# Eleven state copies moved to the end of GpSimd's list in a two-layer decoder step

**Profile.** How to read it: one execution, slowest core, us unless ns; L and a number is a source line. 1 busy time by engine, 2 the same in 40 slices (tenths; PEclk the granted TensorE clock), 3 DMA queues, 4 the chain that set the end, 5 groups by cost and what they waited for, 6 DMA issues and landing times.

```text
span 825.4 us, 12527 instructions
## 1 busy us (share of the span) xinstructions
PE 728.9 (88%) x4785; PEld 391.0 (47%) x4785; DVE 409.9 (50%) x1052; ACT 220.4 (27%) x620; POOL 162.7 (20%) x202
## 2 busy tenths in 40 slices
PE   6597999988998997866999899799998779999896
PEld 4355555444554334323554555465563335554543
DVE  3113698999956653456344124552754625321214
ACT  5143113134114200002244423122420024242222
POOL 0513401112330233420101050410241001001000
PEclk9988999999999898987999999799999889999999
DMA  8653889689895768695495578497879976857901
GB/s 289 204 186 116 311 331 334 252 299 393 300 361 167 285 216 289 212 367 203 163 333 171 187 255 318 138 365 287 293 277 397 368 271 241 297 175 254 354 11 54
DMA packets 67827, 213.09 MB, mean 258 GB/s; under 512 B 5056, under 2 KB 28784, under 8 KB 61880
## 3 DMA queue, kind: packets, MB, share of 16 engines
q0 software_dynamic: 20320, 142.55, 46.7%
q1 hardware_dynamic: 47288, 69.64, 24.4%
q10 hardware_dynamic: 160, 0.11, 0.0%
HBM read 206.24 MB, written 64.68 MB: 328 GB/s over the span
## 4 chain that ended last, share of the span: by engine, by line
PE 64%; DVE 17%; DMA 7%; ACT 5%; issue 4%; another core or an unknown queue 2%; DVEq 0%; SPq 0%; ACTq 0%
PE psum L935 29%; PE psum L1001 9%; PE psum L946 5%; PE psum L865 5%; DMA ring<-in_w_in_odd 4%; DVE SA L2425 3%; PE psum L916 3%; PE psum L1090 3%; PE psum L1056 2%; DVE ring L2422 2%; PE psum L1323 2%; DMA ring<-in_cache_a_v,index_a 2%; PE psum L1186 1%; PE psum L1244 1%
## 5 line engine op out<-in xcount | busy, mean ns | idle before, releaser
L935 PE MATMUL psum<-ring,XB 128*128 128x512 f32 (+3 forms) x760 | 334.9, 595 | 8.6 <-DMA ring<-in_w_in_odd 6.4
L935 PEld LDWEIGHTS psum<-ring,XB 128*128 128x128 f32 x760 | 146.5, 198 | 169.5 <-issue 158.3
L1001 PE MATMUL psum<-Z,ring 128*128 128x512 f32 x256 | 118.7, 610 | 1.5 <-issue 1.2
L1001 PEld LDWEIGHTS psum<-Z,ring 128*128 128x128 f32 x256 | 47.7, 195 | 62.6 <-issue 61.5
L1896 DVE TENSOR_TENSOR RT<-Z,const 128x128 f32<-128x128 f32 (+6 forms) x43 | 11.5, 267 | 122.7 <-ACT Z L1557 94.6
L1557 ACT ACTIVATE Z<-psum,stat 128x512 f32<-128x512 f32 (+3 forms) x38 | 24.1, 634 | 170.7 <-PE psum L935 163.2
L946 PE MATMUL psum<-ring,XB 128*8 128x128 f32 (+3 forms) x1664 | 50.9, 268 | 8.7 <-issue 7.2
L946 PEld LDWEIGHTS psum<-ring,XB 128*8 128x8 f32 x1664 | 41.9, 90 | 27.5 <-issue 26.3
L1721 ACT ACTIVATE SM<-SM,stat 128x128 f32<-128x128 f32 (+4 forms) x56 | 26.9, 480 | 74.5 <-DVE stat L2085 73.4
L865 PE MATMUL psum<-const,Z 128*128 128x128 f32 (+4 forms) x172 | 24.2, 270 | 18.4 <-DVEq L2544 10.8
L1579 ACT COPY Z<-psum 8x128 f32<-8x128 f32 (+3 forms) x104 | 26.1, 251 | 42.7 <-PE psum L946 29.2
(11 more groups left out here) (382 smaller groups left out, 907.9 us busy)
## 6 DMA issues: line engine op xcount, KB each, us to landing
ring<-in_w_in_odd SPq DMA_DIRECT2D x9, 2048.0 KB, 14.7
ring<-in_w_in_even SPq DMA_DIRECT2D x6, 2048.0 KB
ring<-in_cmp_w SPq DMA_DIRECT2D x4, 2048.0 KB
ring<-in_w_in_odd SPq DMA_DIRECT2D x8, 1024.0 KB
out_s_d_k<-in_state_d_k POOLq DMA_DIRECT2D x8, 1022.0 KB
out_s_d_v<-in_state_d_v POOLq DMA_DIRECT2D x8, 1022.0 KB
Z<-in_cmp_w POOLq DMA_DIRECT2D x5, 1024.0 KB
ring<-in_state_d_v POOLq DMA_DIRECT2D x5, 1024.0 KB, 7.1
```

The costliest lines, as they stand in the source:

```text
L935: last = mm(out[:, 0:n], xT[:, k, t * 128:(t + 1) * 128], w[:, k * n:(k + 1) * n], start=k == 0, stop=k == KT - 1)
L1001: last = mm(out[:, h * 512:(h + 1) * 512], w[:, (r % 16) * CH + h * 128:(r % 16) * CH + h * 128 + 128], rowsT[:, at:at + 512], start=r == ...
```

**Old kernel.**

| what | value |
|---|---|
| time, median of 3 runs | 824.44 us (821.78 to 825.28) |
| profiled execution, its time / its span | 827.23 us / 825.4 us |
| TensorE matmul busy (PE) | 728.9 us, 88% of the span |
| VectorE (DVE), ScalarE (ACT), GpSimd (POOL) busy | 409.9, 220.4, 162.7 us |
| chain of waits: PE, DVE, DMA, ACT | 64%, 17%, 7%, 5% |
| GpSimd's queue | 142.55 MB, 46.7% of 16 engines' span |
| SyncE's queue | 69.64 MB, 24.4% |
| copies by size, 8 each for keys and values | 1022.0, 254.0 and 255.5 KB, and a largest kind without a size |
| DMA rate, 609 to 620, 620 to 630, 630 to 640 us | 344, 446, 356 GB/s |
| 754 to 765, 765 to 775, 775 to 785, 785 to 795 us | 387, 279, 374, 4 GB/s |
| last value load issued by GpSimd | 753.55 us, four copies behind it up to 756 us |

**Task.**

```python
D_MODEL, SEQ, DEC_BATCH, PAST_LEN, HEAD_DIM, D_HEADS, C_WINDOW = 1024, 256, 8, 1024, 128, 4, 512
D_PAIRS = ((128, 1), (512, 4), (2048, 16))

def odd_layer(x, pos, pre_w, post_w, w_in, w_out, cmp_pos, cmp_w1, cmp_w2, past):
    parts = split_cols(rmsnorm(x, pre_w) @ w_in, ODD_SPLITS)
    ...
        kw_all = jnp.concatenate([s_wk, kwin], axis=1)
        vw_all = jnp.concatenate([s_wv, vwin], axis=1)
        kd_all = [jnp.concatenate([d_bufs[2 * g], kd[g]], axis=1) for g in range(n_g)]
        vd_all = [jnp.concatenate([d_bufs[2 * g + 1], vd[g]], axis=1) for g in range(n_g)]
    ...
    oc = nsa_attention(qc, gl, kc_all, vc_all, fetch_k, fetch_v, kw_all, vw_all, kw0, pos, ...)
    od = dilated_attention(qd, kd_all, vd_all, pos0s, pos)
    mix = jnp.concatenate([oc.reshape(B, T, C_WIDTH) * jax.nn.silu(gc), od.reshape(B, T, D_WIDTH) * jax.nn.silu(gd)], axis=-1)
    y = x + rmsnorm(mix @ w_out, post_w)
    keep = lambda a, w: a[:, a.shape[1] - min(w, a.shape[1]):]
    d_new = []
    for g, (w, _) in enumerate(D_PAIRS):
        d_new += [keep(kd_all[g], w), keep(vd_all[g], w)]
    return y, (kcr, vcr, ksel, vsel, keep(kw_all, C_WINDOW), keep(vw_all, C_WINDOW), *d_new)
```

**Change tried.** The number of copies behind five of GpSimd's loads becomes zero: the two of recent keys (`wk0_0` had one by its prefix `wk`, `wk0_1` two) and three of dilated keys (`dk1_0` two, `dk1_1` two, `dk2_0` four). The copies keep their order, so those that were issued there are now taken by the loads behind, and eleven more are left over at the end of the list.

```diff
         MOVED_AFTER = dict(ak=1, ck=1, cv=1, dk=1, wk=1, wv=2, ak0_0=0, ak0_1=0, rows1_2=4, av7_1=3, bv_1=3, bv_3=4,
-                           ck1_1=2, dk0_0=2, dk0_1=2, wk0_1=2, dk2_0=4, dk1_0=2, dk1_1=2, dv0_0=2, dv0_1=2)
+                           ck1_1=2, dk0_0=2, dk0_1=2, wk0_1=0, wk0_0=0, dk2_0=0, dk1_0=0, dk1_1=0, dv0_0=2, dv0_1=2)
```

**Predicted.** TensorE, busy almost throughout, was taken as the bound of the stretch; 9 us gained in the middle against 13 to 15 us given back at the end made about 5 us slower: 829.5 us, range 817 to 838.

**After the run.** The edit cost 1.8% of the run time.

| what | before | after |
|---|---|---|
| time, median of 10 runs | 825.17 us | 839.23 us |
| ratio | | 1.0175, 95% interval 1.0148 to 1.0203 |
| profiled execution, time / span | 827.23 / 825.4 us | 840.25 / 838.4 us |
| TensorE matmul busy | 728.9 us (88%) | 724.7 us (86%) |
| weights' wait of TensorE in the second layer | 4.17 and 2.19 us, input projection | 21.69 us, output projection |

The account below looks back on a forecast made before the run.

Parts of the forecast that it names:

- the wait at the end: Output projection: TensorE would newly wait 13 to 16 us for the output weights, queued beside the copies.
- the waits for projection weights in the middle go: Second layer's input projection: idle of 4.17 and 2.19 us and slow blocks vanish, 11.0 us at most, 9 counted.
- the output weights land when the copies are through: End of kernel: output weights issued beside about 9 MB of remaining copies land only once those are done.
- the first output weights land 28 to 32 us after their issue: End of kernel: first half, issued at 766.50, lands at 795 to 798, by an earlier load's 31.67 us.
- the output projection wants its weights 15.3 us after their issue: Output projection: weights issued at 766.50 us are wanted by TensorE at 781.82.
- about 3 us of mixing can be done during the wait: Output projection: about 3 us of the mixing after the first block is done while TensorE waits for weights.
- a slow block of 2.5 us follows: Output projection: after the wait for weights, a slow block costs 2.5 us.
- the copies do not set the end: End of kernel: all copies land near 806 us, so the final wait for them does not set the end.
- The strongest way to the other side: Output weights share engines evenly with copies, land by about 780; whole gain stays, 815 us; faster by over 0.5%: 0.25.

**Why the prediction was wrong: right sign, but the wait at the end was undersized and a second one was missed.**

The main cause, shown: eleven more copies stand in the queues when SyncE issues its last transfers, and these land late. TensorE waits 21.69 us for the output weights, where it did not wait before, and ScalarE reads the first block of the output projection only at 801.7 us, when the new state rows, issued behind those weights, have landed. With the eleven copies left out the kernel took 814.55 us instead of 839.23, and both waits were gone. With all copies kept, but held until the output weights, the post-norm weights and the state rows had landed, it took 820.69 us, again without them. So of the 24.7 us that the copies cost at the end 18.5 come from what they stand beside, and about 6 from their ending last. The two waits end about a microsecond apart, and no run took away one alone.

- **That the waits for projection weights in the middle go, worth 9 us: right.** Idle times of 4.17 and 2.19 us went to nothing and the two blocks behind them from 9.51 and 9.21 us to 7.13 and 8.39; in this stretch the kernel gained 9.6 us. The output projection was ready 11.70 us earlier, but 1.12 of that stood there before the first copy that the change moves, and 0.98 came later, where before the change TensorE's granted clock had been 0.50 for 3 us.
- **That the output weights land when the copies are through: right, and now seen in packets.** From 756 to 786 us GpSimd's queue moved 392 packets and SyncE's 389 (128 each from 766 to 776), of 22.8 and 2.1 KB on average, so the weights got 0.80 MB of 9.76. The Trainium skill, page "DMA: Bandwidth & Descriptors", section "Queues, rings and completion order", says that each DMA engine goes round the queues that have work and changes over only between packets; the trace agrees on the turns, 128 to 128, though no run shows that a packet of the profile is a packet of the page. Issuing the copies a moment after the weights did not help: 850.55 us in one run and a wait of 26.93 us, so the order of issue is not the reason.
- **That the first output weights land 28 to 32 us after their issue: the step that failed.** They took 35.9 us (755.78 to 791.65). The bytes were well sized, the rate was not. The estimate took over the 31.67 us of an earlier load, in a stretch where the queues moved 11.79 MB from 640 to 672 us, 369 GB/s, with loads to on-chip memory among the copies. At the end they moved 11.87 MB from 756 to 791.65 us, 333 GB/s. Almost only copies from HBM to HBM were left there: from 756 to 786 us the queues moved 325 GB/s in all, the copies 298 of it, and most of the weights had still to come behind them. In the kernel that held the copies back they moved at 288 GB/s. The 387 GB/s that the prediction quoted held for a mixed stretch too. That the lower rate comes from the copies' going from HBM to HBM was not isolated by a run; only the rates themselves are measured.
- **That the output projection wants its weights 15.3 us after their issue (766.50 to 781.82): slightly off.** Work ahead of it got faster as well, and the distance shrank to 14.2 us (755.78 to 769.96). Together with the longer load that makes 35.9 - 14.2 = 21.7 us of waiting instead of 13 to 16.
- **That about 3 us of mixing can be done during the wait: wrong way round.** ScalarE does not take the first block before the new state rows have been stored, and these stood behind the weights in the same queue. They landed at about 801.6 us, and the row behind the first block had 2.90 us of idle time before it instead of 1.67. That is 1.23 us lost where 3 were to be saved. The prediction has no term for these rows. With the copies cut into short rows TensorE waited 18.29 us for the weights, but this second wait, almost hidden here behind the first, came out in full, 19.06 us, and the kernel took 851.35 us.
- **That a slow block of 2.5 us follows: right in kind, it was 1.71 us** (8.74 against 7.03). The block began while TensorE, after its standstill, was granted 0.50 of full speed. Before the change the block of 9.51 us ran where the granted clock was 0.66 on average, from 640 to 650 us, and it was 1.00 from 650 to 660.

The sum as predicted: about 14.5 of waiting, -3 of mixing, +2.5 of a slow block, -9 of gain, 5 us slower. As measured: 21.69 + 1.23 + 1.71 - 11.70 = 12.93 us; the medians differ by 14.1, about what 12.93 comes to without the 1.12 us that the profiled execution was ahead before the change could act. Wait and mixing are 7.2 and 4.2 us worse than predicted, gain and slow block 2.7 and 0.8 us better (of the 2.7 the stretch of the gain itself has 0.6), together 7.9. **That the copies do not set the end: right**; they were through at about 786 us, sooner than the 806 predicted.

The strongest way to the other side, an even share for the output weights, did not happen: they got 0.80 of 9.76 MB while the copies stood.

**What to carry to other kernels.**

Before a transfer that nobody waits for is moved, list what else is issued while it is still in the queues, and what waits for that: here 9 MB of copies met the output weights and the state rows behind them, and 24.7 us separate the kernel with them from the one without. Size the backlog with the rate of such transfers where little else moves (288 to 298 GB/s for these copies, not the 369 to 387 of a mixed stretch), and add the waiting transfer's own time behind it. Where the copies must go to the end, let them wait until the last transfers that an engine needs have landed: that alone took the kernel from 839.23 to 820.69 us, though not clearly below the 824.81 of before, since the copies then end last.

**What the runs showed of the hardware that was not expected.**

- Two queues with work went one packet for one packet, 128 to 128 in 10 us, and the copies' packets were on average some ten times as large: 392 packets and 8.95 MB against 389 and 0.80 MB in 30 us. Copies asked for in rows of 2 KB went in packets of 4.3 KB, still in turn (382 to 383), and the total fell to 244 GB/s in a window of 10 us that had 296, and to 298 from 325 over 30 us. Why the rate fell was not tried.
- Behind the backlog even issuing stood still: SyncE's issue of the 512 KB of post-norm weights took 24.46 us in the chain of waits of the changed kernel. Before the change SyncE spent 3.94 us on it with the wait ahead of it counted; with the wait counted it was 29.12 us after the change, and 34.92 us when the copies were issued behind the weights. Everything that SyncE issues after it is late too. How many transfers the queue takes before that happens was not tried.
